# One transformer layer with attention, gated spatial units and 32 experts: dependency records per slice in place of per buffer

**Profile.** How to read it: one execution, slowest core, us unless ns; L and a number is a source line. 1 busy time by engine, 2 the same in 40 slices (tenths; PEclk the granted TensorE clock), 3 DMA queues, 4 the chain that set the end, 5 groups by cost and what they waited for, 6 DMA issues and landing times.

```text
span 2710.6 us, 32294 instructions; the slowest of 8 cores (2695.8 to 2710.6 us)
## 1 busy us (share of the span) xinstructions
PE 2144.1 (79%) x12992; PEld 1141.0 (42%) x12992; DVE 821.5 (30%) x1201; ACT 503.3 (19%) x634; POOL 339.6 (13%) x496
## 2 busy tenths in 40 slices
PE   1299989888988999998567686776869677785966
PEld 1244454443433444443565344443435434452532
DVE  2422012223152222121223243351524243252523
ACT  3444004554332111100320001000000001000000
POOL 1000000000001110101001112122221212222120
PEclk9999989998998999999557898897989888797977
DMA  9503322100326465686103999999999999999997
GB/s 193 165 1 46 48 32 43 20 1 1 63 32 92 64 86 70 80 191 95 27 0 53 165 163 163 163 161 164 164 162 162 164 164 163 164 164 162 161 165 192
DMA packets 219122, 296.12 MB, mean 109 GB/s; under 512 B 13280, under 2 KB 197728, under 8 KB 214624
## 3 DMA queue, kind: packets, MB, share of 16 engines
q0 software_dynamic: 210576, 255.92, 65.8%
q1 hardware_dynamic: 8400, 38.15, 4.0%
HBM read 541.53 MB, written 8.39 MB: 203 GB/s over the span
## 4 chain that ended last, share of the span: by engine, by line
PE 58%; DMA 29%; DVE 7%; issue 3%; ACT 2%; POOL 1%; DVEq 0%; ACTq 0%; POOLq 0%; SPq 0%
DMA arena<-weu 21%; PE ps L695 8%; PE ps L970 8%; DMA arena<-wed 6%; PE ps L418 6%; PE ps L460 4%; PE ps L751 4%; PE ps L929 4%; PE ps L916 3%; PE ps L620 2%; PE ps L710 2%; PE ps L713 2%; PE ps L804 2%; DVE arena L575 2%; PE ps L566 2%
## 5 line engine op out<-in xcount | busy, mean ns | idle before, releaser
L929 PE MATMUL ps<-arena 128*128 128x512 bf16 x1024 | 342.3, 500 | 272.3 <-DMA arena<-weu 158.7
L929 PEld LDWEIGHTS ps<-arena 128*128 128x128 bf16 x1024 | 114.5, 117 | 489.2 <-issue 432.6
L916 PE MATMUL ps<-arena 128*128 128x128 bf16 x4096 | 248.5, 223 | 1.7 <-issue 1.6
L453 DVE CAST arena<-ps 128x1024 bf16<-128x1024 f32 (+1 forms) x111 | 127.4, 1148 | 394.5 <-PE ps L939 122.2
L916 PEld LDWEIGHTS ps<-arena 128*128 128x128 bf16 x4096 | 241.4, 100 | 1.9 <-issue 1.9
L451 ACT ACTIVATE arena<-ps 128x512 bf16<-128x512 bf16 (+3 forms) x112 | 94.2, 841 | 747.3 <-PE ps L916 295.2
L970 PE MATMUL ps<-arena 128*128 128x512 bf16 x1024 | 224.2, 379 | 6.8 <-DVE arena L453 6.3
L695 PE MATMUL ps<-arena 128*128 128x512 bf16 x1024 | 223.1, 381 | 0.1
L972 DVE TENSOR_TENSOR arena<-arena,ps 128x1024 f32<-128x1024 f32 x128 | 156.3, 1221 | 76.7 <-PE ps L970 76.6
L418 PE MATMUL ps<-arena 128*128 128x512 bf16 x768 | 176.8, 384 | 0.0
L317 POOL DMA_DIRECT2D arena<-w_in x72 | 53.9, 774 | 931.4 <-PE ps L620 252.8
(11 more groups left out here) (156 smaller groups left out, 2344.4 us busy)
## 6 DMA issues: line engine op xcount, KB each, us to landing
arena<-weg POOLq DMA_DIRECT2D x128, 512.0 KB, 30.8
arena<-weu POOLq DMA_DIRECT2D x128, 512.0 KB, 31.5
arena<-wed POOLq DMA_DIRECT2D x128, 512.0 KB, 28.8
arena<-w_in POOLq DMA_DIRECT2D x72, 512.0 KB, 12.1
arena<-xo SPq DMA_DIRECT2D x16, 1024.0 KB, 10.8
arena<-xp SPq DMA_DIRECT2D x8, 1024.0 KB, 9.5
arena<-wout POOLq DMA_DIRECT2D x16, 512.0 KB, 15.6
out<-arena SPq DMA_DIRECT2D x8, 1024.0 KB, 3.9
```

The costliest lines, as they stand in the source:

```text
L453: S.op("dve", lambda e: e.tensor_copy(out_ap, in_ap), reads=reads, writes=writes)
L916: S.op("pe", (lambda e, cc=cc, c_=c_, j=j: e.matmul(psG[:, cc * 128:(cc + 1) * 128], h2[:, j, c_ * 128:(c_ + 1) * 128], Sm[:, j, :], start ...
L929: S.op("pe", (lambda e, k=k, c_=c_, w3=w3, bank=bank: e.matmul(ps[:, bank, :], XeT[sl][:, c_, :], w3[:, k, :], start=(c_ == 0), stop=(c_ = ...
```

**Starting point.**

| what | value |
|---|---|
| median of 2 runs | 2712.95 us (2712.05 to 2713.86) |
| the profiled execution, its time | 2712.12 us |
| its span (core 1, the slowest; the others from 2695.8) | 2710.6 us |
| PE busy | 2144.1 us, 79% |
| DVE busy | 821.5 us, 30% |
| ACT busy | 503.3 us, 19% |
| POOL busy | 339.6 us, 13% |
| moved by DMA | 296.12 MB |

**Task.**

```python
h = rms_norm(x, norm1_g);  z = h @ w_in
u, v = gelu(z[u]), gelu(z[v]);  q, k, va = z[q], z[k], z[va]
y_sgu = chunked_sgu(u, v, ...) @ w_proj_sgu          # per 128 tokens, causal
y_fox = forgetting_attention(q, k, va, f) @ w_proj_fox   # 8 heads of 128
x = x + (g_sgu * y_sgu + g_fox * y_fox) @ w_out
h2 = rms_norm(x, norm2_g)
# experts: top group of 4, top 2 of its 8 experts, gates from two softmaxes
x = x + sum over the two chosen e of gate_e * (silu(h2 @ w_g[e]) * (h2 @ w_u[e])) @ w_d[e]
```

**Patch.** Four records that stood for several slices become one record for each slice, and one buffer is doubled:

- `b_ss` becomes `b_ssl[0..15]`, one for each column of statistics (phase 1 and `p9_tile`).
- `rinv` becomes two buffers, `rinv2[hb]`, with a record each (attention).
- `b_Sm` and `b_Sg` become eight records each, one for each slice `j` (experts).

No instruction is added, removed or moved on any engine. What changes is the list of waits. On DVE 447 waits for DVE's own semaphore go, net: 15 at the reciprocal of L575 and 432 at the one-hots (14 remain there that name an earlier, long finished write). On ACT 15 waits for DVE go, at the squaring of L366 for tiles 1 to 15. On PE 224 waits for DVE are added, at the transposes of `Sg`: each transpose now waits for its own slice, where the first one waited for all eight. The waits of `p9_tile` stay as they were. The core of the diff:

```diff
-        b_ss = Buf("ss")
+        b_ssl = [Buf("ss%d" % i) for i in range(16)]
...
             S.op("act", lambda e: e.activation(out=junk[:, 0:width], in_=src_ap, func=AF.Square, accum_out=ssv[:, col:col + 1]),
-                 reads=[b_src], writes=[b_junk, b_ss])
+                 reads=[b_src], writes=[b_junk, b_ssl[col]])
...
-        rinv = cv(TR + 6 * KB, 2 * KB)
-        b_rinv = Buf()
+        rinv2 = [cv(TR + 6 * KB, 2 * KB), cv(TR + 20 * KB, 2 * KB)]
+        b_rinv2 = [Buf(), Buf()]
...
-                S.op("dve", (lambda e, hb=hb: e.reciprocal(rinv, ps[:, 6 + hb, :])), reads=[bps[6 + hb]], writes=[b_rinv])
+                S.op("dve", (lambda e, hb=hb: e.reciprocal(rinv2[hb], ps[:, 6 + hb, :])), reads=[bps[6 + hb]], writes=[b_rinv2[hb]])
...
-        b_Sm, b_Sg, b_sil = Buf("Sm"), Buf("Sg"), Buf("sil")
+        b_Sm = [Buf("Sm%d" % j) for j in range(8)]
+        b_Sg = [Buf("Sg%d" % j) for j in range(8)]
...
                 S.op("dve", (lambda e, j=j: e.tensor_scalar(Sm[:, j, :], iota_f, posm[:, j, ex:ex + 1], None, ALU.is_equal)),
-                     reads=[b_tab, b_const], writes=[b_Sm])
+                     reads=[b_tab, b_const], writes=[b_Sm[j]])
...
-                S.op("pe", (lambda e, j=j: e.transpose(psTr[:, j, :], Sg[:, j, :], ident_bf)), reads=[b_Sg, b_const], writes=[bps[6]])
+                S.op("pe", (lambda e, j=j: e.transpose(psTr[:, j, :], Sg[:, j, :], ident_bf)), reads=[b_Sg[j], b_const], writes=[bps[6]])
...
-                         reads=[b_h2[j], b_Sm], writes=[bps[b0 + cc // 4]])
+                         reads=[b_h2[j], b_Sm[j]], writes=[bps[b0 + cc // 4]])
```

More of the change, by code:

```diff
@@ L366, in rms_stats @@
             S.op("act", lambda e: e.activation(out=junk[:, 0:width], in_=src_ap, func=AF.Square, accum_out=ssv[:, col:col + 1]),
-                 reads=[b_src], writes=[b_junk, b_ss])
+                 reads=[b_src], writes=[b_junk, b_ssl[col]])
             S.op("act", lambda e: e.activation(out=rtv[:, col:col + 1], in_=ssv[:, col:col + 1], func=AF.Sqrt, scale=1.0 / width, bias=epsc),
-                 reads=[b_ss, b_const], writes=[b_ss])
-            S.op("dve", lambda e: e.reciprocal(rstdv[:, col:col + 1], rtv[:, col:col + 1]), reads=[b_ss], writes=[b_ss])
+                 reads=[b_ssl[col], b_const], writes=[b_ssl[col]])
+            S.op("dve", lambda e: e.reciprocal(rstdv[:, col:col + 1], rtv[:, col:col + 1]), reads=[b_ssl[col]], writes=[b_ssl[col]])
         def phase1_tile(i):
@@ L377, in phase1_tile @@
             S.op("dve", lambda e: e.scalar_tensor_tensor(out=xn[sl], in0=xs[sl], scalar=rstdv[:, i:i + 1], in1=g1B, op0=ALU.mult, op1=ALU.mult),
-                 reads=[b_xs[sl], b_ss, b_g1B], writes=[b_xn[sl]])
+                 reads=[b_xs[sl], b_ssl[i], b_g1B], writes=[b_xn[sl]])
             pst = ps[:, 2 * sl:2 * sl + 2, :].bitcast(BF16).rearrange("p a (k n) -> p (a k) n", n=128)
@@ L526, in build @@
         b_PT = [Buf() for _ in range(3)]
-        rinv = cv(TR + 6 * KB, 2 * KB)
-        b_rinv = Buf()
-        alias(b_PT + [b_rinv], b_tsq + b_trt)
+        rinv2 = [cv(TR + 6 * KB, 2 * KB), cv(TR + 20 * KB, 2 * KB)]
+        b_rinv2 = [Buf(), Buf()]
+        b_rinv = b_rinv2[0]
+        alias(b_PT + b_rinv2, b_tsq + b_trt)
         def chunks_for(q0):
@@ L574, in att_fin @@
             for hb in range(2):
-                S.op("dve", (lambda e, hb=hb: e.reciprocal(rinv, ps[:, 6 + hb, :])), reads=[bps[6 + hb]], writes=[b_rinv])
-                S.op("dve", (lambda e, hb=hb: e.tensor_tensor(out=oT[:, h, hb * 512:(hb + 1) * 512], in0=ps[:, 4 + hb, :], in1=rinv, op=ALU.mult)),
-                     reads=[bps[4 + hb], b_rinv], writes=[b_oT[h]])
+                S.op("dve", (lambda e, hb=hb: e.reciprocal(rinv2[hb], ps[:, 6 + hb, :])), reads=[bps[6 + hb]], writes=[b_rinv2[hb]])
+                S.op("dve", (lambda e, hb=hb: e.tensor_tensor(out=oT[:, h, hb * 512:(hb + 1) * 512], in0=ps[:, 4 + hb, :], in1=rinv2[hb], op=ALU.mult)),
+                     reads=[bps[4 + hb], b_rinv2[hb]], writes=[b_oT[h]])
         for h in range(8):
@@ L684, in build @@
         b_g7 = [Buf(), Buf()]
-        alias(b_sgS + b_sgF + b_g7, b_PT + [b_rinv, b_st, b_st2[1], b_bt, b_off] + b_vn + b_QT)
+        alias(b_sgS + b_sgF + b_g7, b_PT + b_rinv2 + [b_st, b_st2[1], b_bt, b_off] + b_vn + b_QT)
         g7 = {"u": 0}
@@ L788, in p9_tile @@
         def p9_tile(i):
-            S.op("act", lambda e: e.activation(out=junk2, in_=x1[:, i, :], func=AF.Square, accum_out=ssv[:, i:i + 1]), reads=[b_x1[i]], writes=[b_junk2, b_ss])
-            S.op("act", lambda e: e.activation(out=rtv[:, i:i + 1], in_=ssv[:, i:i + 1], func=AF.Sqrt, scale=1.0 / 2048, bias=epsc), reads=[b_ss, b_const], writes=[b_ss])
-            S.op("dve", lambda e: e.reciprocal(rstdv[:, i:i + 1], rtv[:, i:i + 1]), reads=[b_ss], writes=[b_ss])
+            S.op("act", lambda e: e.activation(out=junk2, in_=x1[:, i, :], func=AF.Square, accum_out=ssv[:, i:i + 1]), reads=[b_x1[i]], writes=[b_junk2, b_ssl[i]])
+            S.op("act", lambda e: e.activation(out=rtv[:, i:i + 1], in_=ssv[:, i:i + 1], func=AF.Sqrt, scale=1.0 / 2048, bias=epsc), reads=[b_ssl[i], b_const], writes=[b_ssl[i]])
+            S.op("dve", lambda e: e.reciprocal(rstdv[:, i:i + 1], rtv[:, i:i + 1]), reads=[b_ssl[i]], writes=[b_ssl[i]])
             S.op("dve", lambda e: e.scalar_tensor_tensor(out=h2f, in0=x1[:, i, :], scalar=rstdv[:, i:i + 1], in1=g2B, op0=ALU.mult, op1=ALU.mult),
-                 reads=[b_x1[i], b_ss, b_p9c], writes=[b_h2f])
+                 reads=[b_x1[i], b_ssl[i], b_p9c], writes=[b_h2f])
             S.op("act", lambda e: e.activation(out=h2[:, i, :], in_=h2f, func=AF.Copy), reads=[b_h2f], writes=[b_h2[i]])
@@ L881, in build @@
         assert T2 + 16 * KB <= 207 * KB
-        b_Sm, b_Sg, b_sil = Buf("Sm"), Buf("Sg"), Buf("sil")
+        b_Sm = [Buf("Sm%d" % j) for j in range(8)]
+        b_Sg = [Buf("Sg%d" % j) for j in range(8)]
+        b_sil = Buf("sil")
         b_AT = [Buf(), Buf()]
@@ L885, in build @@
         b_XeT = [Buf(), Buf()]
-        alias([b_Sm, b_Sg, b_sil] + b_AT + b_Aa + b_XeT, [b_bt, b_off, b_st, b_st2[1]] + b_g7 + b_sgS + b_sgF + b_PT + [b_rinv] + b_scr)
+        alias(b_Sm + b_Sg + [b_sil] + b_AT + b_Aa + b_XeT, [b_bt, b_off, b_st, b_st2[1]] + b_g7 + b_sgS + b_sgF + b_PT + b_rinv2 + b_scr)
         urot = {"i": 0}
@@ L896, in onehots @@
                 S.op("dve", (lambda e, j=j: e.tensor_scalar(Sm[:, j, :], iota_f, posm[:, j, ex:ex + 1], None, ALU.is_equal)),
-                     reads=[b_tab, b_const], writes=[b_Sm])
+                     reads=[b_tab, b_const], writes=[b_Sm[j]])
             for j in range(8):
                 S.op("dve", (lambda e, j=j: e.tensor_scalar(Sg[:, j, :], iota_f, posm[:, j, ex:ex + 1], gate[:, j, ex:ex + 1], ALU.is_equal, ALU.mult)),
-                     reads=[b_tab, b_const], writes=[b_Sg])
+                     reads=[b_tab, b_const], writes=[b_Sg[j]])
         def sgt_tr(ex):
```

**Effect.** Run time stayed within half a per cent, down by 0.27%.

The changed kernel takes 2706.89 us (median of 22 runs; the kernel before 2713.86 us, median of 21 beside it). The ratio is 0.9973, 95% interval 0.9961 to 0.9985: some 7 us less, 4 to 11. A second series on another chip gave 0.9981 (0.9971 to 0.9991), 5 us less. The forecast was 4.9 us less. In some executions the cores of a die are granted a lower clock, and these are left out of all ratios, so that the moved copy in the kernel before has no timed comparison left and two profiles (the run with PE waiting for all eight slices, the run with the moves alone) are used only for phase 1 and the one-hots of expert 0.

What follows compares the result with a forecast made beforehand. PE's products bound the kernel through attention, gates and output, then the DMA of expert weights; 1.3 (attention) + 3.6 (one-hots of expert 0) = 4.9 us less than 2712.12 gives 2707.2, median 2708.0, 8-in-10 range 2697 to 2719.

Steps and rivals of the forecast that it cites:

- A removed wait of DVE for itself: DVE's instructions in attention and one-hots: each removed wait saves 0.19 us; rival that such waits are free, chance 0.08.
- Phase 1: ACT's squares of even tiles start earlier but DVE's reciprocals do not: 0, bounds 0 to 11.7 us.
- Attention: Seven changes of head: one removed DVE wait each, ahead of the second reciprocal, 7 x 0.19 = 1.3 us less.
- The one-hots of expert 0: Before expert 0's gathers: 2.7 us from fourteen removed DVE waits plus 0.9 us from overlapped PE transposes, 3.6 us less.
- The up to 1.8 us of clock that I left out: Expert 0's gathers: PE's clock might rise before them, up to 1.8 us more, in the range but not the sum.
- Experts 1 to 31: PE's 15.8 us of waits for one-hots turn into longer waits for weights: term 0.
- The slower rival: Experts after a combine: DVE without gaps delays POOL's issue 2.9 us at seven places, 20 us, giving 2728; chance 0.08.

Runs made afterwards that it cites:

- the moved copy: DVE's copy of an odd phase 1 tile put behind the next even tile's reciprocal and product: 0.9936 in the changed kernel, no timed ratio in the kernel before.
- the run with PE waiting for all eight slices: Kernel before with finer one-hot records, but each PE transpose waits for all eight slices, so only DVE's waits for itself go: 0.9991.
- the run with the moves alone: Kernel before, without finer records, with reordered phase 1 tiles, attention second-half products and expert 0 gathers: 0.9880.
- twice the one-hots: Changed kernel with the sixteen one-hots of experts 1 to 31 written twice in succession: 0.9987 to the kernel before.
- the three moves: Changed kernel with reordered phase 1 tiles, attention second-half products and expert 0 gathers: 2688.02 us, 0.9819; again 0.9846.
- the part runs: Kernel before with one part of the change each: statistics 1.0007, reciprocals 0.9994, one-hots 0.9994, one-hots with PE waiting for all 0.9991.

**Why the prediction was right, and where it was not.**

The time, 2706.9 us, is 1.1 us from the forecast of 2708.0, and its sign held, as did its mechanism but for one step in attention. That it came so near is in part luck: the gain was 7 us (5 in the second series) and not 4.9, but the kernel before measured 2713.9 us beside it, 0.9 more than the 2713.0 from which the forecast was taken. By its steps:

- A removed wait of DVE for itself, 0.19 us: right, 0.20 us at the reciprocal (0.187 of them the gap) and 0.20 at the one-hots. The Trainium skill ("VectorE: DVE Perf Modes", section "The DRAIN you can't avoid") says that a semaphore between such instructions costs nothing. The trace disagrees: 6.54 us against 3.70 us for sixteen instructions.
- Phase 1, 0: right, by all the runs. What was late next was DVE's copy, and the moved copy showed it.
- Attention, 1.3 us: mis-sized; it is 3.2 us by nine profiles. The step that failed is the sentence that the wait ahead of the first reciprocal "is covered, as DVE idled there until PE was through". The wait itself is covered, but having it made the start 0.07 us later. This (six times) and the 0.20 (seven times) account for 1.8 us of the 2.2 us by which PE's waits fell, and the pause at the sixth change for the rest. The last 1.0 us of the 3.2 goes with PE's busy time in attention, 195.5 us with two buffers and 196.9 with one (means). With the three moves a shorter wait went with a full clock; that the change itself gave clock back is likely, not shown.
- The one-hots of expert 0, 3.6 us: right, 3.5 us. Its parts are 2.8 from DVE, where I had 2.7, and 0.7 from the split on PE, where I had 0.9. The up to 1.8 us of clock that I left out did not come: from the first gather to the first gate product it was 11.1 us before and 11.2 after.
- Experts 1 to 31, 0: right within the spread; 15.8 us of PE's waits for one-hots went, 10 us more of waits for weights came, and the DMA stayed busy throughout. The stretch is 2.1 us longer (1204.5 us), within what cores of one profile differ by (1198 to 1206 us before).
- The slower rival, POOL kept from issuing: not in this change, and not with twice the one-hots. Of the lock that "SBUF — State Buffer" of the Trainium skill describes ("Who interferes with whom"), only DVE's side could be what is seen: the eight L899 of the earlier trace rows take 4.43 us beside POOL's issues and 3.52 us without. That the lock is the reason isn't shown.

So of the 7 us, 6.7 are shown by stages, 3.2 in attention and 3.5 at expert 0; attention's 1.9 us too little was the only miss of size.

**What to carry to other kernels.**

For a false dependency ask what releases the instruction next; here it was the engine's own program order in phase 1 and the DMA among the experts, and of 462 waits that went, all but some 28 bought nothing by themselves. What did pay was small instructions of one engine in succession on the path to the end, where each wait for itself is 0.20 us, about as much as the instruction takes without it. A short wait of PE can cost more than its length when the clock comes down with it: look at the granted clock of a stage before pricing its stalls.

**What the runs showed of the hardware that I had not expected.**

- A wait on a second semaphore that is long met delays DVE by 0.07 us (0.39 us from PE's product to the reciprocal against 0.33).
- DVE's queue has pauses that no wait explains, on all cores at the same instruction: 0.35 us at the sixth change of head in the kernel before, 0.19 us after the first one-hot in two of the part runs. They come and go with the kernel.
- PE at 1.00 in attention with waits of 1.5 us at each change of head, at 0.93 to 0.97 with 2.3 us and 0.91 to 0.95 with 2.6 us: 10 us of 221 beside the last 0.8 us of each wait.
- Eight transposes with a met wait each take the 0.61 us of eight with one wait.
- The stretch of the experts took 1202 to 1222 us, by chip and not by kernel: at most 4.1 us between the kernels of one chip, up to 19 us between chips.
